# The ring of split weight operands begins 64 bytes lower in a hybrid decoder layer on 8 cores

## The edit

The base of the six slots goes from 17,472 to 17,408 bytes above `at_blocks`, so the ring begins at byte 204,672 = 1599 x 128. `blocks` and `square_junk` end 1,024 bytes below it. Sizes, instructions, semaphores and the order of work are the same.

```diff
         at_blocks = a0 + 7 * 16 * KB
         blocks = at(at_blocks, "blocks", [P, 8, BANK], F32)
         square_junk = at(at_blocks, "square_junk", [P, 4, D], F32)
-        ops = [at(at_blocks + 17472 + 4 * KB * i, "op%d" % i, [P, 2, BANK], F32R) for i in range(RING)]
+        ops = [at(at_blocks + 17 * KB + 4 * KB * i, "op%d" % i, [P, 2, BANK], F32R) for i in range(RING)]
```

## The program it belongs to

```python
def _swiglu(h, w_in, w_out):
    gate, up = jnp.split(h @ w_in, 2, axis=-1)
    return (jax.nn.silu(gate) * up) @ w_out

x = x + 0.5 * _swiglu(_rmsnorm(x, norm_ffn1[l]), w_ffn1_in[l], w_ffn1_out[l])
x = x + _hybrid_mixer(_rmsnorm(x, norm_mix[l]), w_mix_in[l], b_forget[l], w_pool[l],
                      pool_scale[l], conv_w[l], w_mix_out[l])
x = x + 0.5 * _swiglu(_rmsnorm(x, norm_ffn2[l]), w_ffn2_in[l], w_ffn2_out[l])
return _rmsnorm(x, norm_final)
```

## Where the time went without the edit

| what | value |
|---|---|
| time, median of 3 runs | 961.04 us (960.99 to 961.6) |
| the profiled execution: its own time, its span | 961.25 us, 959.4 us (cores: 952.2 to 959.4) |
| TensorE (PE) busy | 925.4 us, 96% of the span |
| weight load (PEld), VectorE (DVE), ScalarE (ACT) busy | 780.2, 671.6 and 449.8 us |
| the chain of waits, by engine | PE 84%, DMA 7%, DVE 5%, ACT 2% |
| the longest waits of TensorE | 17.4 us for xc_B, 2.6 us for x_nat, 2.0 us for tri, 2.0 us for op |
| mean granted clock | 0.983 to 0.990 on the eight cores |

### Profiler output for the unedited kernel

How to read it: one execution, slowest core, us unless ns; L and a number is a source line. 1 busy time by engine, 2 the same in 40 slices (tenths; PEclk the granted TensorE clock), 3 DMA queues, 4 the chain that set the end, 5 groups by cost and what they waited for, 6 DMA issues and landing times.

```text
span 959.4 us, 12130 instructions; the slowest of 8 cores (952.2 to 959.4 us)
## 1 busy us (share of the span) xinstructions
PE 925.4 (96%) x4712; PEld 780.2 (81%) x4712; DVE 671.6 (70%) x999; ACT 449.8 (47%) x693; POOL 7.3 (1%) x22
## 2 busy tenths in 40 slices
PE   3789999999999999999999999999999999999997
PEld 3788788888888888888787788888889998769996
DVE  3578766666666666667467876777836885889995
ACT  5544433343433433343343444465724634677773
POOL 0000000000000000000000000000010000000000
PEclk8799999999999999999999999999999999999999
DMA  9102532483325423251599432343302330699990
GB/s 279 52 20 72 140 99 66 124 236 101 99 67 139 104 86 99 81 150 56 160 309 308 160 117 82 111 126 109 131 24 88 133 127 5 218 336 339 339 324 24
DMA packets 28584, 135.25 MB, mean 141 GB/s; under 512 B 2576, under 2 KB 2640, under 8 KB 17008
## 3 DMA queue, kind: packets, MB, share of 16 engines
q1 hardware_dynamic: 28032, 133.50, 45.2%
q0 software_dynamic: 352, 0.73, 0.2%
q10 hardware_dynamic: 144, 0.26, 0.1%
HBM read 113.77 MB, written 20.71 MB: 140 GB/s over the span
## 4 chain that ended last, share of the span: by engine, by line
PE 84%; DMA 7%; DVE 5%; ACT 2%; issue 1%; SPq 0%; DVEq 0%; ACTq 0%
PE ps L1744 80%; DMA raw<-hidden 3%; DMA hidden<-blocks 2%; DMA x_nat<-in_x 1%; PE ps L1951 1%; DMA zone<-in_w_out 1%; DVE w_cols L1101 1%; DVE xc_B L1101 1%; ACT bt L660 1%; ACT xc_B L660 1%; DVE pt L1101 1%; DVE op L1101 1%; PE ps L2015 0%; PE ps L1953 0%; DVE blocks L1095 0%
## 5 line engine op out<-in xcount | busy, mean ns | idle before, releaser
L1744 PE MATMUL ps<-xc_B,op 128*128 128x512 f32 (+1 forms) x1008 | 226.3, 381 | 17.4 <-DVE xc_B L1101 17.4
L1744 PE MATMUL ps<-xc_T,op 128*128 128x512 f32 x960 | 230.8, 396 | 0.9 <-ACT part L660 0.9
L1744 PEld LDWEIGHTS ps<-xc_B,op 128*128 128x128 f32 x1008 | 181.4, 196 | 55.1 <-DVE xc_B L1101 18.2
L1744 PEld LDWEIGHTS ps<-xc_T,op 128*128 128x128 f32 x960 | 180.2, 188 | 45.2 <-ACT part L660 2.0
L1744 PE MATMUL ps<-op,op 128*128 128x512 f32 x924 | 210.6, 390 | 2.0 <-DVE op L1101 2.0
L1744 PEld LDWEIGHTS ps<-op,op 128*128 128x128 f32 x924 | 173.2, 188 | 39.3 <-DVE op L1101 3.5
L660 ACT ACTIVATE op<-raw 128x512 fp32r<-128x512 f32 x205 | 127.3, 625 | 105.0 <-PE ps L1744 91.4
L1101 DVE TENSOR_TENSOR op<-raw,op 128x512 fp32r<-128x512 f32 x205 | 139.5, 687 | 52.9 <-ACT op L660 52.6
L660 ACT ACTIVATE part<-ps 128x512 f32<-128x512 f32 x80 | 47.9, 599 | 128.5 <-PE ps L1744 128.5
L660 ACT ACTIVATE op<-zone 128x512 fp32r<-128x512 f32 x77 | 48.6, 631 | 96.3 <-PE ps L1744 92.1
L1101 DVE TENSOR_TENSOR op<-zone,op 128x512 fp32r<-128x512 f32 x77 | 53.0, 689 | 48.6 <-ACT op L660 48.6
(11 more groups left out here) (198 smaller groups left out, 909.4 us busy)
## 6 DMA issues: line engine op xcount, KB each, us to landing
raw<-in_w_in SPq DMA_DIRECT2D x43, 1024.0 KB, 14.3
raw<-hidden SPq DMA_DIRECT2D x14, 1024.0 KB, 5.4
hidden<-blocks SPq DMA_DIRECT2D x11, 1280.0 KB, 8.5
raw<-in_w_out SPq DMA_DIRECT2D x11, 1024.0 KB, 21.3
zone<-in_w_out SPq DMA_DIRECT2D x8, 1024.0 KB, 15.8
raw<-in_wm_in SPq DMA_DIRECT2D x8, 1024.0 KB, 5.1
hidden<-blocks SPq DMA_DIRECT2D x11, 512.0 KB, 3.5
raw<-hidden SPq DMA_DIRECT2D x7, 768.0 KB, 4.4
```

Of the source, the lines that this page charges most:

```text
L1744: ins = pe.matmul(dst, w_of(a, k), x_of(b, k), start=first and k == ks[0] and (a, b) == PASSES[0], stop=last and k == ks[-1] and (a, b) == ...
```

## A guess before measuring

The prediction took TensorE to bound the kernel where the ring is read: 1776 wide matmuls at 7.2 ns less each give 12.8 us, 961.0 - 12.8 = 948.2 us. It predicted 948.5 us, range 945.5 to 962.0.

## Timing with the edit

The edit saved 1.4% of the run time.

| | before | after |
|---|---|---|
| median time | 961.04 us | 948.48 us |
| ratio, 95% interval | | 0.9862 (0.9849 to 0.9876) |
| the profiled execution: its own time, its span | 961.25, 959.4 us | 947.4, 945.6 us |
| TensorE busy | 925.4 us | 911.4 us |
| VectorE, ScalarE busy | 671.6, 449.8 us | 671.6, 451.2 us |

The account below looks back on a forecast made before the run.

Parts of the forecast that it names:

- TensorE bounds the stage: Where the ring is read, TensorE is busy without a gap, so all 12.8 us saved are on the path.
- the quick and the slow groups: Matmuls at 390 to 393 ns against xc/op at 395 and 396 ns in FFN1's first products, sorted by operand address.
- the other engines are not the cause: In FFN1's first products, 396 ns stand also where plain products run with a DMA almost idle; ScalarE and VectorE follow TensorE.
- the stretch named for it: Plain products between 72 and 90 us, said to show 396 ns with a DMA almost idle.
- it might lie in the xc tiles or the order of products: First products: phase a coincidence, time stays at 961 us; chance 0.25 for within 0.2%.
- a moving operand on the odd phase: Down projection: op/op is quick by it and loses 924 x 7.2 ns = 6.7 us, giving 967.7; slower 0.11.
- The sum: FFN1's first products: 960 + 816 = 1776 wide matmuls at 7.2 ns each save 12.8 us.
- the keys: The mixer's keys read neither operand from the ring; 12.00/54 = 222.2 ns a matmul, even phase and quick.
- The narrow matmuls: The narrow first products, which may give some tenths of a us more.
- the wide term: 1776 wide matmuls of FFN1's first products, 7.2 ns less each, 12.8 us in all.
- the rule itself: Pairs of one phase modulo 128 bytes are quick; putting the ring on the even phase saves 7.2 ns per wide xc/op matmul.
- the odd pair: FFN1's first products: xc on a multiple of 128 bytes, ring 64 off one; this pair of two phases is slow.

## Looking back

### Why the prediction was right, and where its rule was not

The main cause of the 12.6 us: in FFN1's first products every matmul reads its stationary operand from the ring and its moving operand from an xc tile, and the time from one matmul to the next depends on the distance of the two addresses modulo 256 bytes. The change takes that distance from 192 to 0, and a wide matmul (512 columns) from 233.3 to 226.7 ns, start to start. That is 11.5 of the 14.0 us that TensorE's busy time fell by, and TensorE has hardly a gap in these stages, so it reaches the end. The other 2.5 us come from the 192 narrow matmuls (256 columns) at the start, and not from their pace: 53 of them ran at a granted clock of 1.2 GHz before and 23 after.

The point forecast of 948.5 us met 948.48 us. One of its mechanisms was right, for the wide matmuls, and the close meeting is in part luck, as the terms below show.

- That TensorE bounds the stage and each ns of it counts: right. Its busy time fell by 14.0 us and the profiled span by 13.8; VectorE and ScalarE ate nothing, as the idle rest of the span stayed at 34.0 and 34.2 us.
- That the quick and the slow groups are told apart by the addresses of the two operands, with no work, wait or byte changed: right for the wide matmuls, and shown. With the ring back in its old place and the xc tiles moved up by the same 64 bytes the kernel took 949.1 us. With a distance of 64 put into the down projection, which the change does not touch, its matmuls went from 389 to 392 ns.
- That the other engines are not the cause: right in the result, but the stretch named for it was a poor witness. Between 72 and 90 us, where DMA was said to be almost idle, its share was 0.28 as a mean, with VectorE busy for 14.1 of 18 us and ScalarE for 5.5; what shows it is that the quick and slow durations hold for every matmul of a 200 us stretch.
- The rivals. That it might lie in the xc tiles or the order of products, with no gain then: refuted by the same two kernels. That a moving operand on the odd phase is what makes the down projection quick, so that it would lose 6.7 us: it lost nothing (210.6 us before, 210.3 after).
- The sum, 1776 matmuls at 7.2 ns for 12.8 us: the wide ones gave 11.5 us, 6.5 ns each by their busy time. The 7.2 came from dividing windows by the matmuls in them. A window counts a matmul that its edge cuts as a whole one, and the shorter the window, the more that shifts: 60 us by 266 give 225.6 ns and 12 us by 54 give 222.2, where both stretches run at 226.7 from start to start; 200 us by 859 give 232.8, for 233.3. So the keys were no quicker than the down projection, and the step is 6.6 ns.
- The narrow matmuls, put down for some tenths more on the same ground, were wrong in their mechanism. At the full clock they became slower by the new distance, 119.6 ns from start to start in place of 116.2. TensorE's busy time in them fell by 2.5 us all the same, because fewer ran at 1.2 GHz, where one takes 213 ns: 53 before and 23 after on the cores that the profiles show, 51 to 54 on six of the eight cores before and 16 to 24 on all eight after. The prediction had no term for the clock, and whether the address or chance brought it is not shown. So this gain cancels the 1.3 us by which the wide term was too large, by luck; the point was better than its terms.
- The step that failed is the rule itself, that a pair is quick when both operands have one phase modulo 128 bytes. For 512 columns the period is wrong, and for 256 columns the distance of 0 is no gain at all. With the ring a further 128 bytes lower both begin on multiples of 128, and the kernel took 960.9 us, which is nearly the time before; with it 256 or 512 bytes lower it took 948.1 and 947.8 us. The period is 256. The rows of before could not tell: every pair in those rows was at a distance of 0 or of 192 modulo 256, so 128 and 256 sorted them alike. The rule also took the odd pair as one case: at a distance of 64 the other way round the kernel took 954.1 us, at 228.9 ns for a matmul.

The Trainium skill, "SBUF — State Buffer", section "Who interferes with whom", gives TensorE two independent read ports, one for the moving operand and one for LDWEIGHTS, and says that it never waits on anyone. As far as the other engines go the trace agrees: the 884 matmuls between 200 and 400 us have one duration, 389 ns, whether ScalarE and VectorE run beside them or not. But for two independent ports one would expect no effect of the one operand's address on the other, and the measurement differs there: the pace of a stream of matmuls, each with its own weights, depends on the distance of the two addresses by up to 6.6 ns in 233. Whether that is a conflict of the two reads, or something between the reads and the start of the next matmul, no run here shows. The mechanism below the rule stays open.

### What to carry to other kernels

Where TensorE is busy without a gap, compare the duration or the pace of matmuls of one shape between groups; a difference of 7 ns in 390 that holds for every one of them is not noise, and if no engine's load explains it, write down the addresses of the two operands. For 512 moving columns put them at a distance that is a multiple of 256 bytes, which costs nothing but the layout: here a tile moved by 64 bytes gave 1.4%. For 256 columns the same distance was the slowest of the four tried, so measure per shape. Before a group's mean duration is put down to such a cost, look at the granted clock of its stretch and at the spread of its durations: the narrow group's mean fell from 322 to 302 ns while its matmuls at the full clock became slower. A pace is better taken from start to start than from a short window's count. And when rows suggest a period or a rule, look for what they cannot tell apart before it is called a rule; two kernels that move one tile by 128 and by 256 bytes settle it.

### What the runs showed of the hardware that was not expected

- The pace of 512-column fp32r matmuls by distance (moving less stationary, modulo 256 bytes): 226.7 ns at 0, 228.9 at 64, 232.7 at 128, 233.3 at 192. It is not symmetric.
- The pace of the 256-column ones at the full granted clock by the same distance: 119.6 ns at 0, 117.7 at 64, 118.7 at 128, 116.2 at 192. The quickest and the slowest distance have changed places.
- At distance 192 the intervals alternate between 236 and 231 ns, at 64 they go round three values (232, 226, 229, or 229, 231, 226); at 0 they are 227 throughout. After a product at another distance the stream needs three to six matmuls to settle, and after 256-column matmuls at distance 0 it needs five (233, 236, 228, 233, 231 ns).
- Even the quick pace is 226.7 ns for 512 columns, where 512 at the granted 2.4 GHz are 213.3. The Trainium skill, "TensorE: Matmul & The Clock Gate", section "Back-to-back issue gap", gives 518 cycles for an isolated one, which at that clock would be 215.8 ns, an estimate from the page's figure. No stretch read here comes that near; every matmul in them has weights of its own, and whether that makes the rest was not tried.
